# Slot-weight transposes ahead of the last quarter of w_down, and a final norm from squares in channel layout

**Profile.** How to read it: one execution, slowest core, us unless ns; L and a number is a source line. 1 busy time by engine, 2 the same in 40 slices (tenths; PEclk the granted TensorE clock), 3 DMA queues, 4 the chain that set the end, 5 groups by cost and what they waited for, 6 DMA issues and landing times.

```text
span 1743.3 us, 27226 instructions
## 1 busy us (share of the span) xinstructions
PE 1547.4 (89%) x10145; PEld 888.9 (51%) x10146; DVE 763.1 (44%) x1546; ACT 370.0 (21%) x760; POOL 110.8 (6%) x203
## 2 busy tenths in 40 slices
PE   6998898998899999758899898898998999899996
PEld 3675684786566676437434343343343343444444
DVE  2454332335450002474526446346264364454546
ACT  3224112111222100212212212122022121121213
POOL 0211120211000600100000000000000000000000
PEclk9998999999799899879899999999999999999998
DMA  9471208213058234236999999999999999999995
GB/s 312 169 236 51 97 1 308 79 50 109 1 177 293 83 137 153 97 138 245 408 377 426 425 426 424 426 424 425 425 415 425 420 426 425 415 424 421 426 425 210
DMA packets 115091, 494.70 MB, mean 284 GB/s; under 512 B 9947, under 2 KB 27548, under 8 KB 65831
## 3 DMA queue, kind: packets, MB, share of 16 engines
q1 hardware_dynamic: 115034, 493.92, 70.8%
HBM read 487.45 MB, written 6.43 MB: 283 GB/s over the span
## 4 chain that ended last, share of the span: by engine, by line
PE 38%; DVE 7%; DMA 6%; issue 4%; ACT 2%; DVEq 1%; ACTq 0%; SPq 0%
PE ps_moe L1995 26%; DMA ring<-in_w_down 5%; PE ps_moe L1972 5%; DVE hid L2223 2%; PE ps_moe L2055 2%; PE ps_moe L1629 2%; DVE h2h L2189 2%; DMA ext<-in_w_gate 1%; PE ps_moe L2015 1%; PE ps_moe L1941 1%; PE ps_moe L2011 1%; DVE hid L2226 1%; DVE work L2198 1%; ACT h2h L1894 1%; PE ps_moe L2046 1%
## 5 line engine op out<-in xcount | busy, mean ns | idle before, releaser
L772 PE MATMUL ps_mix<-hT,ring 128*128 128x320 f32 x896 | 261.6, 448 | 10.2 <-ACT cbuf L679 6.7
L772 PEld LDWEIGHTS ps_mix<-hT,ring 128*128 128x128 f32 x896 | 174.2, 197 | 88.6 <-issue 12.7
L1995 PE MATMUL ps_moe<-ring,hT_moe 128*64 128x512 f32 x672 | 155.6, 621 | 3.2 <-ACT hT_moe L1911 3.2
L1995 PE MATMUL ps_moe<-ext,xg 128*64 128x512 f32 x672 | 151.6, 609 | 3.6 <-issue 3.4
L1995 PE MATMUL ps_moe<-ring,xg 128*64 128x512 f32 x672 | 147.1, 594 | 0.0
L2223 DVE TENSOR_SCALAR hid<-ps_moe 128x256 f32<-128x256 f32 (+1 forms) x96 | 48.8, 508 | 144.7 <-PE ps_moe L1941 109.6
L1995 PEld LDWEIGHTS ps_moe<-ring,hT_moe 128*64 128x64 f32 x672 | 54.1, 144 | 97.0 <-issue 96.6
L1972 PE MATMUL ps_moe<-ring,hT_moe 128*32 128x256 f32 x1216 | 80.6, 409 | 25.3 <-DMA ring<-in_w_down 15.7
L1995 PEld LDWEIGHTS ps_moe<-ext,xg 128*64 128x64 f32 x672 | 48.8, 141 | 96.7 <-issue 95.9
L2198 DVE TENSOR_TENSOR work<-work,ps_moe 128x640 f32<-128x640 f32 x124 | 96.0, 815 | 1.1
L1995 PEld LDWEIGHTS ps_moe<-ring,xg 128*64 128x64 f32 x672 | 47.1, 137 | 91.0 <-issue 91.0
(11 more groups left out here) (412 smaller groups left out, 2124.1 us busy)
## 6 DMA issues: line engine op xcount, KB each, us to landing
ext<-in_w_gate SPq DMA_DIRECT2D x128, 1024.0 KB, 16.3
ring<-in_w_up SPq DMA_DIRECT2D x128, 1024.0 KB, 16.9
ring<-in_w_down SPq DMA_DIRECT2D x128, 1024.0 KB, 15.0
ring<-in_w_in SPq DMA_DIRECT2D x18, 2048.0 KB, 8.8
ring<-in_w_ada SPq DMA_DIRECT2D x12, 2048.0 KB, 11.2
ext<-in_state_gdn_rec SPq DMA_DIRECT2D x8, 512.0 KB, 6.9
out_rec_sample<-ext SPq DMA_DIRECT2D x8, 512.0 KB, 6.1
ring<-in_w_branch_b SPq DMA_DIRECT2D x2, 2048.0 KB, 8.4
```

Of the source, the lines that this page charges most:

```text
L772: last = nc.tensor.matmul(out, ring[:, place(i), k, P * j:P * j + P], rhs[:, k, :], start=k == 0, stop=k == NC - 1)
L1995: ends = [nc.tensor.matmul(ps[MID * a:MID * a + MID, bank + blk, :], lhs(blk, c), w[:, k, HALF * a:HALF * a + HALF], start=c == 0 and not ...
```

**Old kernel.**

| what | value |
|---|---|
| time, median of 3 runs | 1738.71 us (1735.91 to 1741.01) |
| span of the profiled execution | 1743.3 us |
| TensorE matmul (PE) busy | 1547.4 us, 89% |
| VectorE (DVE) busy | 763.1 us, 44% |
| ScalarE (ACT) busy | 370.0 us, 21% |
| HBM read | 487.45 MB |
| chain that ended last, share of the span: PE, DVE, DMA, issue, ACT | 38%, 7%, 6%, 4%, 2% |

**Computes.**

```python
def rms_norm(x, w):
    xf = x.astype(jnp.float32)
    y = xf * lax.rsqrt(jnp.mean(xf * xf, axis=-1, keepdims=True) + NORM_EPS)
    return (y * w.astype(jnp.float32)).astype(x.dtype)
...
    # each of 32 experts, on the tokens that chose it (top 4 of 32, softmax over the four)
        gate = xb @ w_gate[e] + b_gate[e]
        up = xb @ w_up[e] + b_up[e]
        gate = jnp.minimum(gate, SWIGLU_LIMIT)
        up = jnp.clip(up, -SWIGLU_LIMIT, SWIGLU_LIMIT)
        glu = gate * jax.nn.sigmoid(SWIGLU_ALPHA * gate)
        return ((up + 1.0) * glu) @ w_down[e] + b_down[e]
...
    y = jnp.zeros((N, D), jnp.float32).at[tok_sorted].add(rows.astype(jnp.float32) * w_sorted[:, None])
...
    x = x + g2 * ffn.reshape(Bn, T, D)
...
    y_prompt = rms_norm(xp, final_norm_w)
    y_sample = rms_norm(xs, final_norm_w)
```

**Patch.** In every expert but the first, the transposes of the slot weights, with the wait for the previous expert's last addition (`comb_s`), stand before the last quarter (piece 3 of 4) of w_down and not behind it. ScalarE copies them without waiting for the last quarter; it waits for that only ahead of scaling the rows. VectorE makes `put` and the slot weight at the end of the expert's body and not at the start of the next one.

In the final norm, ScalarE squares `x2T` in channel layout, four times two channel groups; TensorE sums the squares over the channels by products with a column of ones (24 small products into bank 6 and 7, twelve of them behind the last addition); VectorE, ScalarE and VectorE take mean, root and reciprocal once for the three tiles. The transposes to rows become products with a diagonal that holds the norm weight (`weigh`, made by ScalarE from the identity), and what is left per tile is a scaling by the reciprocal root, one half by ScalarE and one by VectorE. The broadcast load of the norm weight is gone.

```diff
@@ -1792,14 +1792,18 @@
             QUARTER = D // NSTRIP
 
             flat_ext = ext[:].rearrange("p q k n -> p (q k n)")
-            final_w, square = flat_ext[:, 0:D], flat_ext[:, D:2 * D]
-            yrows = flat_ext[:, 2 * D:(2 + NTILE) * D].rearrange("p (a d) -> p a d", a=NTILE)
+            squares = flat_ext[:, 0:NC * T].rearrange("p (c t) -> p c t", c=NC)
+            weigh = flat_ext[:, NC * T:NC * T + D].rearrange("p (c n) -> p c n", c=NC)
+            yrows = flat_ext[:, 4 * D:(4 + NTILE) * D].rearrange("p (a d) -> p a d", a=NTILE)
+            final_w = vecs[:, 16:24]
             power = sb("power", [P, NTILE], st)
             root_of = sb("root_of", [P, 1], st)
-            x_s, y_s, yt_t, final_d, out_d = (sem(x) for x in ("fn_x_s", "fn_y_s", "fn_yt_t", "fn_yo_s", "br_out_d"))
-            fsq_s, fmean_s, froot_s = norm[0], norm[2], norm[4]
+            x_s, y_s, yt_t, weigh_s, out_d = (sem(x) for x in ("fn_x_s", "fn_y_s", "fn_yt_t", "fn_yo_s", "br_out_d"))
+            y_act_s = sem("silu_c")
+            fsq_s, fsum_t, fmean_s, froot_s, frstd_s = norm
+            SQ0, SUM0, MEAN0, ROOT0, RSTD0, YACT0 = 2 * NC, 2 * NC, 2, GATED0 + 4, 2, 1
             LAST = E - 1
-            FINAL_BANK, SUM_BANK = (2, 6, 0), (0, 2, 6, 4)
+            FINAL_BANK, SUM_BANK, POWER_BANK = (2, 4, 0), (0, 2, 6, 4), 6
 
             def final_tile(tau):
                 b = FINAL_BANK[tau]
@@ -1860,9 +1864,9 @@
 
                 sp.wait_ge(seat_s, SEAT0 + 2)
                 over_passes(sp, body, lambda b: None, lambda b: sp.wait_ge(piece_t, PIECES * (b * E + LAST) + 1))
-                sp.dma_start(final_w, t["final_norm_w"].rearrange("(a d) -> a d", a=1).to_broadcast([P, D])).then_inc(final_d, 16)
                 for step, tau in enumerate(LAST_FIRST):
                     sp.wait_ge(y_s, step + 1)
+                    sp.wait_ge(y_act_s, YACT0 + step + 1)
                     to = t["y_prompt"][0, P * tau:P * tau + P, :] if tau < 2 else t["y_sample"].rearrange("s t d -> (s t) d")
                     sp.dma_start(to, yrows[0:TILE[tau][1], tau, :]).then_inc(out_d, 16)
                 sp.wait_ge(out_d, 64 + 48)
@@ -1881,7 +1885,6 @@
             def _(act):
                 def take_rows(i):
 
-                    act.wait_ge(piece_t, PIECES * i + PIECES)
                     act.wait_ge(hid_s, 3 * i + 3)
                     act.wait_ge(put_t, i + 1)
                     act.wait_ge(low_s, 4 * i + LOW0)
@@ -1889,6 +1892,7 @@
                         nc.scalar.activation(spare[blk], ps[:, 6 + blk, 0:T], ACT.Copy,
                                              accum_out=scale[:, blk:blk + 1]).then_inc(scale_s, 1)
                     act.wait_ge(weight_s, i + 1 + WEIGHT0)
+                    act.wait_ge(piece_t, PIECES * i + PIECES)
                     for blk in range(2):
                         for a in range(2):
                             nc.scalar.activation(r(yrow[own(a), blk, cols(a)]), ps[own(a), 4 + blk, :], ACT.Copy,
@@ -1914,26 +1918,29 @@
 
                 def epilogue(b):
                     take_rows(b * E + E - 1)
+                    if b:
+                        act.wait_ge(x_s, 3 * b)
 
                 route_scalar(act)
                 act.wait_ge(seat_s, SEAT0 + 2)
                 over_passes(act, body, lambda b: None, epilogue)
 
-                def root(step):
-                    mine = power[0:TILE[LAST_FIRST[step]][1], LAST_FIRST[step]:LAST_FIRST[step] + 1]
-                    act.wait_ge(fmean_s, 2 + step + 1)
-                    nc.scalar.activation(mine, mine, ACT.Sqrt).then_inc(froot_s, 1)
-
+                for c in range(NC):
+                    ins = nc.scalar.activation(weigh[:, c, :], ident[:], ACT.Copy, scale=final_w[:, c:c + 1])
+                ins.then_inc(weigh_s, 1)
                 nc.scalar.activation(root_of[:], ones[:, 0:1], ACT.Sqrt)
+                for j in range(4):
+                    act.wait_ge(comb_s, 4 * LAST + j + 1)
+                    both_c = slice(j, j + 5, 4)
+                    nc.scalar.activation(squares[:, both_c, :], x2T[:, both_c, :], ACT.Square).then_inc(fsq_s, 1)
+                act.wait_ge(fmean_s, MEAN0 + 1)
+                nc.scalar.activation(power[:], power[:], ACT.Sqrt).then_inc(froot_s, 1)
+                act.wait_ge(frstd_s, RSTD0 + 1)
                 for step, tau in enumerate(LAST_FIRST):
                     n = TILE[tau][1]
                     act.wait_ge(yt_t, step + 1)
-                    if step:
-                        act.wait_ge(fsq_s, 2 * NC + step)
-                        root(step - 1)
-                    nc.scalar.activation(halves(square[0:n, :]), final_tile(tau), ACT.Square, scale=D ** -0.5,
-                                         accum_out=power[0:n, tau:tau + 1]).then_inc(fsq_s, 1)
-                root(NTILE - 1)
+                    nc.scalar.activation(yrows[0:n, tau, HALF:D], final_tile(tau)[:, 1, :], ACT.Copy,
+                                         scale=power[0:n, tau:tau + 1]).then_inc(y_act_s, 1)
 
             @block.tensor
             def _(pe):
@@ -1954,7 +1961,7 @@
                                                 start=start, stop=not start)
                     return last
 
-                def strip_product(i, m, bank, lhs, ready=None):
+                def strip_product(i, m, bank, lhs, ready=None, ahead_of_last=None):
 
 
                     ahead = m == 2
@@ -1962,6 +1969,8 @@
                         strip_bias(m, bank, True)
                     for q in range(4):
                         p, rows = 4 * m + q, 2
+                        if q == 3 and ahead_of_last:
+                            ahead_of_last()
                         pe.wait_ge(raw_full[p], 16 * (i + 1))
                         if ready:
                             ready(q)
@@ -1977,7 +1986,7 @@
                             last = strip_bias(m, bank, False)
                         last.then_inc(piece_t, 1)
 
-                def product(i, m, bank, blocks, lhs, ready=None):
+                def product(i, m, bank, blocks, lhs, ready=None, ahead_of_last=None):
 
 
                     ahead = m == 2
@@ -2100,14 +2111,17 @@
                         def ready(q):
                             if q < 2:
                                 pe.wait_ge(hT_s, 3 * i + (3 if blocks == 2 else q + 1 if blocks else 1))
+
+                        def put_ahead():
+                            if not first_of_pass:
+                                pe.wait_ge(comb_s, 4 * i)
+                            if not (first_of_pass and b == 0):
+                                turn_put(i, blocks)
+
                         if blocks == 0:
-                            strip_product(i, 2, 4, lambda c: hT[:, 0, c % 2, strip(c // 2)], ready)
+                            strip_product(i, 2, 4, lambda c: hT[:, 0, c % 2, strip(c // 2)], ready, put_ahead)
                         else:
-                            product(i, 2, 4, blocks, lambda blk, c: hT[:, blk, c % 4, MID * (c // 4):MID * (c // 4) + MID], ready)
-                        if not first_of_pass:
-                            pe.wait_ge(comb_s, 4 * i)
-                        if not (first_of_pass and b == 0):
-                            turn_put(i, blocks)
+                            product(i, 2, 4, blocks, lambda blk, c: hT[:, blk, c % 4, MID * (c // 4):MID * (c // 4) + MID], ready, put_ahead)
 
                     by_width(mine, b, down)
                     if first_of_pass and b == 0:
@@ -2152,20 +2166,47 @@
                 def final_turn(tau, j):
                     t0, n = TILE[tau]
                     for k in (j, 4 + j):
-                        last = nc.tensor.transpose(final_tile(tau)[:, k // 4, P * (k % 4):P * (k % 4) + P], x2T[:, k, t0:t0 + n],
-                                                   ident[:])
+                        last = nc.tensor.matmul(final_tile(tau)[:, k // 4, P * (k % 4):P * (k % 4) + P], x2T[:, k, t0:t0 + n],
+                                                weigh[:, k, :], start=True, stop=True)
                     return last
+
+                def add_square(tau, k):
+                    t0, n = TILE[tau]
+                    return nc.tensor.matmul(ps[0:n, POWER_BANK + tau % 2, tau:tau + 1], squares[:, k, t0:t0 + n], ones[:, 0:1],
+                                            start=k == 0, stop=k == NC - 1)
+
+                def add_squares(j):
+
+                    pe.wait_ge(fsq_s, SQ0 + j + 1)
+                    for tau in range(2):
+                        for k in (j, 4 + j):
+                            add_square(tau, k)
+                    if j == 3:
+                        for k in range(NC):
+                            last = add_square(2, k)
+                        return last
 
                 route_tensor(pe)
                 pe.wait_ge(seat_s, SEAT0 + 2)
                 over_passes(pe, body, lambda b: None, epilogue)
```

(52 more changed lines are left out.)

**After the run.** Change in run time: +0.88%.

The changed kernel takes 1754.24 us (median of five, 1743.16 to 1757.31) against 1740.68 us of the kernel before in the same comparison: ratio 1.0088, 95% interval 1.0067 to 1.0109. It is slower by about 0.9%, some 12 to 19 us.

What follows compares the result with a forecast made beforehand. Weight transfers were taken to bound the expert loop, with the tail fully exposed. From 1738.7 us, 2.3 for the tail and 1 for the loop were subtracted, giving 1735.4 us, range 1731.5 to 1738.8.

Steps and rivals of the forecast that it cites:

- Behind the last addition 6.5 us were booked: Tail: Square 0.8, twelve square sums 2.6, mean to reciprocal 1.0, three tiles 2.1; 6.5 us, 2.7 less than before.
- twelve sums in 2.6 us: Tail, TensorE: twelve square sums behind the last addition, with loads of 0.25 us or less each, 2.6 us.
- A turn by product was booked as the transpose it replaces: Final norm's turns to rows: products with the diagonal and plain transposes were booked at the same cost.
- Mean, root and reciprocal once, two engines sharing the tiles: Tail: these made once for all three tiles, 1.0 us; three tiles shared by two engines, 0.7 each, 2.1 us.
- 0.4 of that was booked: Stores at the end: they bunch up, the third starts behind the second; the tail's gain of 2.7 becomes about 2.3 us.
- In the last expert the moved transposes were to gain nothing: Last expert: the same add holds the transposes, and the last quarter ends before the slot weights need it; no gain.
- The loop was to gain 1 us, give or take 2: Expert loop: over five or six shallow dips, wide experts start up to 1.2 us sooner where w_down's last quarter is late.
- bound by transfers, as said: Expert loop: weight transfers set the pace, at 425 GB/s in nearly every stretch, falling only where TensorE frees pieces late.
- The strongest way to the other side: Expert loop: held-back last quarter deepens five or six dips by 1.3 us each, outweighs the tail, about 1744 us.
- the dips: Expert loop: stretches where the DMA rate falls below 425 GB/s because TensorE lags; one at 411 GB/s is worth 1.0 us.

**Why the prediction was wrong.**

The prediction was 1735.4 us, a gain of 3 us, with a range up to 1738.8 us; a loss of over 0.3% was given a chance of 0.06. The change cost 0.88% (0.67 to 1.09), about 15 us. The main cause is the new final norm, which makes TensorE the bound of a tail that it had not bound: alone it costs 7.6 us (ratio 1.0044, 1.0026 to 1.0062). The second is the moved transposes, which alone cost 4.9 us, in the loop (ratio 1.0028, 1.0008 to 1.0047). Together that is 0.72%, inside the interval of the whole change.

- **Behind the last addition 6.5 us were booked, where before it took 9.2.** Wrong, and the step that decided. In the trace of the changed kernel the last addition ends at 1718.73 us and the last scaling at 1737.39, 18.7 us later. Booked on TensorE were twelve sums in 2.6 us, with the other twelve and all turns hidden under VectorE's additions. Those last sums took 3.5 us; what stood before them, turns and the other sums that were booked as hidden, took 11.0 us behind the last addition (1718.73 to 1729.74). TensorE began its turns only at 1717.89 us, 0.8 us before the last addition ended, as it had begun late before too (1729.96 us against an addition that ended at 1731.16). The code has the first turn wait for the first of the four additions alone, and that had ended at 1715.18, the last work of TensorE ahead of it at 1715.57. What held TensorE until 1717.89 is not shown. In the trace a 16 KB transfer on an instruction queue starts 3.0 us ahead of the first turn (2.6 in the kernel before), so loading of code is a candidate.
- **A turn by product was booked as the transpose it replaces.** Wrong, by a factor of two in instructions. In fp32 each product is two instructions: 48 for the turns instead of 24, and 48 more for the 24 square sums, 96 in all. With plain transposes put in place of the products (the norm weight left out) the tail of the one execution is 4.3 us shorter (18.5 against 22.75 us from the start of the last addition to the end), at the same half clock. A sum with one moving column is paid by the load of its 128 columns: eight such instructions took 0.95 us at full clock. With the sums left out the tail is 9.1 us shorter. The Trainium skill, "TensorE: Matmul & The Clock Gate", section "LDWEIGHTS (loading the stationary operand)", says that a load's time goes with its columns; by its formula an estimate for 128 columns is 128 / 1.2 = 107 ns. The trace is near that at full clock (0.95 / 8 = 119 ns) and at twice it at half clock (1.71 / 8 = 214 ns), and the measurement decides.
- **The clock was not booked at all.** TensorE stood idle for 2.3 us before the turns (1715.57 to 1717.89), as it had for 2.0 us in the kernel before, and at 1719.0 the granted clock went from 2.4 to 1.2 GHz. Before, it fell 1.1 us into the turns, and 3.2 of their 4.3 us ran at half speed; the plain transposes took 2.81 us at full clock in the profile with the old norm and the moved transposes. In the changed kernel all of the tail's TensorE work but the first 1.1 us ran at half speed, 17 us long. In the profile with the new norm and the old loop the clock fell 4.8 us later and the tail was 4.7 us shorter (18.05 us). With the sums left out the clock was back after 3.4 us; in all three profiles with the new norm and its sums it stayed down to the last turn, although the engine was busy throughout.
- **Mean, root and reciprocal once, two engines sharing the tiles.** Right in kind: mean to reciprocal is 1733.35 to 1734.07, 0.7 us (1.0 booked), a half tile 0.69 to 0.75 us (0.7 booked). But the third tile waited 1.1 us more for TensorE. From the last scaling to the end it is 3.8 us, before 3.0; 0.4 of that was booked.
- **In the last expert the moved transposes were to gain nothing.** Wrong against the landing of the last piece, in the change's favour: from the start of the last quarter to the last addition it is 9.8 us where it was 12.3, since VectorE's addition was done (1706.14 us) before that piece landed, and the transposes were out of the way. From the transposes to the last addition nothing changed, as booked: 11.2 us, and 11.3 before.
- **The loop was to gain 1 us, give or take 2, because a wide expert starts sooner.** Wrong in sign. The loop is bound by transfers, as said: in six profiles its length is the lost transfer time and 866.5 to 869.2 us more. So an earlier TensorE only waits longer, and the wait moved to the worst place. With the moved transposes alone TensorE waits seven times 1.3 us for w_gate just before a wide expert (before: once 0.2 us). In three of the eight wide experts the clock then falls twice, 10.2 us at half speed by the trace's record of it, and they take 54.2 to 54.4 us instead of 51; behind one of them the transfers run dry (139 GB/s for 3 us). Such experts are 7 of 32 in the four profiles with the new loop, and 0 of 16 in the two with the old one. Lost transfer time went from 16.3 us in an execution without them to 25.1 us in one with three. With the wait filled by six useless transposes the longest wide expert was 52.6 us and the lost transfer time 18.0 us, but the ratio to before, 1.0013 (0.9994 to 1.0031), is not clear of the 1.0028 without the filling. The Trainium skill, "TensorE: Matmul & The Clock Gate", section "HAM oscillation — how this bites in real kernels", describes a kernel in which waits for DMA of about 3 to 5 us between groups of matmuls let the clock fall, so that the next group starts at half speed. The trace agrees in part. The waits here are 1.3 us, and four of the seven were followed at once by a fall (granted clock 0.67 in the 3.4 us around the start of the wide expert). The changed kernel's own profile has the same seven waits and no such fall, and the second fall comes 34 us into the expert.
- **The strongest way to the other side** was named as a held-back last quarter that deepens the dips, at 1744 us. The way exists, though the larger loss is in the tail; it was tried for the wide experts only. Where the narrow experts keep the old order, putting the transposes of the wide ones alone ahead of their last quarter takes the ratio to before from 1.0011 (0.9994 to 1.0029) to 1.0087 (1.0067 to 1.0108) and the lost transfer time of the profile from 12.7 to 20.6 us. With the narrow experts' transposes moved too, the whole move costs 0.28%.

What stays open: the two halves of the move (TensorE's order; VectorE's `put` at the end of the body) cost 0.17% and 0.11% alone, neither clear of zero. Why the wide experts' new order costs 0.76% when the narrow ones keep the old, and so little when they do not, was not found; the profile of that kernel has no long wide expert, and at a mean granted clock of 0.944 to 0.947 four of its executions took 1747.5 to 1755.8 us where six with all transposes moved took 1742.7 to 1747.5. So the clock does not explain all of the loop's loss. How much of the 9.1 us of the square sums is their instructions and how much is the clock that is down with them was not split. The tails are compared by one execution each, and the four longer executions of the changed kernel (1754 to 1757 us) have no profile.

**What to carry to other kernels.**

Before work is moved to TensorE in a tail, ask when TensorE can start it, how many instructions it will be in fp32 (here a product was two, a transpose one), and at which clock: this tail began behind a wait, and with short one-column products in it the clock stayed at 1.2 GHz. In a loop bound by transfers, doing work sooner only moves the wait; keep the wait away from the stage that is closest to the bound, here the wide experts, and look for executions of one kernel that differ by more than the change: one profile may be the one that has not been hit. And try each part of a move by itself and with its partner: half of this one cost more than the whole.

**What the runs showed of the hardware.**

- Eight instructions that each load 128 columns and move one column took 0.95 us at the full clock and 1.71 us at half.
- At half clock 16 instructions of eight fp32 products (128 by 128) took 3.43 us, and the 8 of eight fp32 transposes of the same size 1.97 us.
- TensorE can be busy in every microsecond and stay at the 1.2 GHz level: with turns and one-column sums 17 us long; with turns alone (48 instructions in 7.9 us) the clock was back after 3.4 us. With the new norm alone it fell 6.2 us into a stretch in which TensorE was busy without a break.
- In the four profiles with the new loop a wide expert takes 49.84 to 49.88 us without a fall of the clock, 50.6 to 51.6 us with one of 3.4 us, and 54.2 to 54.4 us with 10.2 us at half speed.
- Executions of one kernel on one chip spread by 14 us (1733.37 to 1747.45 us, the moved transposes alone).
